# Moving one key eviction from VectorE to ScalarE and signalling used probabilities from TensorE after a completion wait

### What is the reference?

```python
def mla_prompt_attend(q_lat, q_rope, ckv, kr):
    for i in range(T // Q_BLOCK):                      # Q_BLOCK = 128, T = 1024
        lo, hi = i * Q_BLOCK, (i + 1) * Q_BLOCK
        s = latent_scores(q_lat[:, lo:hi], q_rope[:, lo:hi], ckv[:, :hi], kr[:, :hi])
        mask = jnp.arange(hi)[None, :] <= jnp.arange(lo, hi)[:, None]
        p = jax.nn.softmax(jnp.where(mask, s, NEG), axis=-1).astype(ckv.dtype)
        outs.append(jnp.einsum('nhts,nsc->nthc', p, ckv[:, :hi]))
    return jnp.concatenate(outs, axis=1)

def mla_sample_attend(q_lat, q_rope, ckv_new, kr_new, ckv_past, kr_past):
    s_past = latent_scores(q_lat, q_rope, ckv_past, kr_past)   # 8 sequences x 4096 past rows
    s_new = latent_scores(q_lat, q_rope, ckv_new, kr_new)
    p = jax.nn.softmax(jnp.concatenate([s_past, s_new], axis=-1), axis=-1)
    return (jnp.einsum('nhts,nsc->nthc', p[..., :P], ckv_past)
            + jnp.einsum('nhts,nsc->nthc', p[..., P:], ckv_new))
```

### What was edited?

Three things are edited in the attention. TensorE, at the end of `turned(u)`, waits until its own transposes of unit `u` have completed and then increments a new semaphore, `p_used`; ScalarE's `probs` waits on it instead of on the two counters of the transposes. In ScalarE's list `late_turned(u)` moves ahead of `page_probs(d - 1)`. The eviction of the first key fill of each step, `keys_out(d, 0)`, moves from VectorE's list to ScalarE's, where it stands behind `page_probs(d - 1)`. The copy itself is of the same size, 128 x 512.

```diff
@@ ScalarE, probs(u)
                     act.wait_ge(nb_ready, u0 + u + 1)
-                    if u0 + u >= 2:
-                        act.wait_ge(pt_bank[0], u0 + u - 1)
-                        if not small:
-                            act.wait_ge(pt_bank[1], r * TB + u // 2)
+                    act.wait_ge(p_used, u0 + u + 1)
@@ ScalarE, one step
                     ropes_out(d)
                     probs(u + 1)
+                    late_turned(u)
                     if d > 0:
                         page_probs(d - 1)
-                    late_turned(u)
+                    keys_out(d, 0)
                     if u > 0:
                         output(u - 1)
                     keys_out(d, 1)
@@ VectorE, one step
                     turned(u)
-                    keys_out(r, d, 0)
                     if d > 0:
                         low_output(u - 1)
                         page_probs_out(r, d - 1)
@@ TensorE, end of turned(u)
                         ins.then_inc(pt_bank[half], 1)
+                    if small:
+                        pe.wait_ge(pt_bank[0], u0 + u + 1)
+                    else:
+                        pe.wait_ge(pt_bank[1], r * TB + u // 2 + 1)
+                    pe.sem_inc(p_used, 1)
@@ TensorE, before all phases
             pe.sem_inc(ds_ready, 1)
+            pe.sem_inc(p_used, 2)
```

More of the change, by code:

```diff
@@ L439, in trunk @@
             sem, ("os_ready", "os_taken", "own_part", "own_taken", "xs_bank", "xs_ready"))
-        masks_ready, newmask_ready, knew_ready, sw_used = map(
-            sem, ("masks_ready", "newmask_ready", "knew_ready", "sw_used"))
+        masks_ready, newmask_ready, knew_ready, sw_used, p_used = map(
+            sem, ("masks_ready", "newmask_ready", "knew_ready", "sw_used", "p_used"))
         vx_ready, vx_taken, sc_ready, nb_ready, p_ready, pn_ready = map(
```

### What did one profiled run look like?

The page is one execution under the profiler, slowest core; times in us unless marked ns, Lnnn a source line. Parts: engine busy times, 40 slices in busy tenths (PEclk is TensorE's granted clock), DMA queues, the critical chain, the costliest instruction groups (busy, mean ns, idle before and its releaser), DMA issues.

```text
span 3129.9 us, 56124 instructions
## 1 busy us (share of the span) xinstructions
PE 2959.1 (95%) x20941; PEld 2664.2 (85%) x20941; DVE 1060.2 (34%) x2234; ACT 631.8 (20%) x1406; POOL 1045.6 (33%) x1072
## 2 busy tenths in 40 slices
PE   6999999879999999999799999999979999999996
PEld 4899998769999999999785767667559999999995
DVE  4667866230010010202345455454550110101114
ACT  5121222141101101011533232322351101010012
POOL 3000002353333333345643323333264334343343
PEclk8999999989999999999999999999989999999998
DMA  6211111543233211111123223131231111111111
GB/s 242 94 46 42 41 42 64 161 127 119 76 101 121 66 49 42 52 45 43 48 88 91 85 62 95 54 101 46 82 101 41 44 50 45 49 47 41 54 39 63
DMA packets 310707, 226.79 MB, mean 72 GB/s; under 512 B 19203, under 2 KB 298614, under 8 KB 310150
## 3 DMA queue, kind: packets, MB, share of 16 engines
q1 hardware_dynamic: 292626, 204.14, 21.4%
q10 hardware_dynamic: 9716, 11.98, 1.1%
q0 software_dynamic: 8192, 8.40, 0.9%
HBM read 212.30 MB, written 12.17 MB: 72 GB/s over the span
## 4 chain that ended last, share of the span: by engine, by line
PE 89%; ACT 4%; DVE 3%; issue 2%; DMA 1%; POOL 1%; SPq 0%; ACTq 0%; DVEq 0%; POOLq 0%; PEldq 0%
PE bank L2023 23%; PE bank L2025 22%; PE bank L2024 22%; PE bank L2526 3%; PE bank L2448 2%; PE bank L2525 2%; PE bank L2469 2%; PE bank L2559 2%; PE bank L2093 1%; ACT hh L880 1%; ACT htmp L881 1%; PE bank L2247 1%; PE bank L2490 1%; PE bank L2219 1%; PE bank L2549 1%
## 5 line engine op out<-in xcount | busy, mean ns | idle before, releaser
L2023 PE MATMUL bank<-hh,whi 128*128 128x344 f32 (+1 forms) x3468 | 1146.1, 330 | 80.5 <-ACT sil L1076 20.8
L2024 PE MATMUL bank<-hl,whi 128*128 128x344 f32 (+1 forms) x3468 | 1120.3, 323 | 0.0
L2025 PE MATMUL bank<-hh,wlo 128*128 128x344 f32 (+1 forms) x3468 | 1119.3, 323 | 0.0
L2023 PEld LDWEIGHTS bank<-hh,whi 128*128 128x128 f32 x3468 | 661.1, 191 | 123.3 <-issue 84.8
L2024 PEld LDWEIGHTS bank<-hl,whi 128*128 128x128 f32 x3468 | 661.4, 191 | 2.4 <-issue 1.2
L2025 PEld LDWEIGHTS bank<-hh,wlo 128*128 128x128 f32 x3468 | 661.3, 191 | 0.6
L680 POOL CAST whi<-wst 128x1024 fp32r<-128x1024 f32 (+4 forms) x222 | 180.7, 814 | 1060.3 <-PE bank L2025 735.6
L682 POOL TENSOR_TENSOR wlo<-wst,whi 128x1024 fp32r<-128x1024 f32 (+4 forms) x222 | 400.6, 1804 | 17.8
L1695 DVE TENSOR_TENSOR atmp<-sil,bank 128x344 f32<-128x344 f32 x132 | 67.7, 513 | 961.8 <-PE bank L2025 947.7
L2023 PE MATMUL bank<-ahi,whi 128*128 128x344 f32 x1056 | 338.3, 320 | 0.1
L2024 PE MATMUL bank<-alo,whi 128*128 128x344 f32 x1056 | 337.4, 320 | 0.0
(11 more groups left out here) (315 smaller groups left out, 3088.2 us busy)
## 6 DMA issues: line engine op xcount, KB each, us to landing
wst<-in_w_gu SPq DMA_DIRECT2D x88, 512.0 KB
adaw<-in_w_ada SPq DMA_DIRECT2D x40, 1024.0 KB, 5.3
pk<-in_cache_ckv SPq DMA_DIRECT2D x256, 128.0 KB, 2.4
wst<-in_w_in_even SPq DMA_DIRECT2D x28, 512.0 KB
wst<-in_w_down SPq DMA_DIRECT2D x32, 384.0 KB
wst<-in_w_down SPq DMA_DIRECT2D x32, 320.0 KB
adae<-in_w_ada SPq DMA_DIRECT2D x4, 2048.0 KB, 16.1
pr<-in_cache_krope POOLq DMA_DIRECT2D x256, 32.0 KB, 2.0
```

Source lines behind the costliest of these rows:

```text
L2023: mm(out, wh_, xh_, start=start, stop=False)
L2024: mm(out, wh_, xl_, start=False, stop=False)
L2025: return mm(out, wl_, xh_, start=False, stop=stop)
```

### How long did it take before?

| what | value |
|---|---|
| median of three runs | 3132.39 us (3131.65 to 3135.31) |
| profiled execution | 3131.65 us, its span 3129.9 us |
| TensorE matmul (PE) busy | 2959.1 us, 95% of the span |
| VectorE, ScalarE, GpSimd busy | 1060.2, 631.8, 1045.6 us |
| first attention round, 1640 to 1735 us | PE busy 88.85 of 95.00 us, VectorE 53.78, ScalarE 30.22 |
| granted TensorE clock, that round and whole span | 0.98 and 0.973 |
| chain that ended last | PE 89%, ScalarE 4%, VectorE 3% |

### What happened to the run time?

Run time went up by 0.9%.

The changed kernel takes 3163.16 us (median of four runs, 3161.6 to 3165.79) against 3133.85 us for the kernel before, run beside it: a ratio of 1.009, 95% interval 1.0076 to 1.0105, about 28 us slower. Ratios compare fast runs taken beside each other, so they need not be the quotients of the two medians given. The forecast was 3159 us, between 3145 and 3173.

A forecast was written before the change was run, and what follows sets the result against it. The prediction took TensorE to bound the attention, its matmuls busy for 88.85 of 95.00 us in the first round. It summed 3132 + 17 (later key copy) + 10 (completion wait) = 3159 us, between 3145 and 3173.

The forecast's parts named there:

- TensorE bounds the attention, and VectorE's relief is worth nothing: Attention: TensorE's matmuls are busy 88.85 of 95.00 us; removing 0.69 us of VectorE work per step, 32 times, relieves an engine with slack.
- ScalarE's queue is full at that moment, so the key copy ends later: Before the page-probability transposes: behind late_turned and pd, ScalarE's key copy ends near 1690.68, 0.44 us later in the step shown.
- That raise: Same wait: up to 0.95 us where pd was the last releaser, so 0.6 us mixed over steps, 28 times, 17 us.
- the prediction's 23 us of waits for the page probabilities: TensorE's waits for the page probabilities before the change, put at 23 us in all, as room for a possible gain.
- The completion wait behind small units costs 0.31 us each, 10 us: End of turned, small units: nothing covers TensorE's wait for its own matmuls, 32 times 0.31 us, 10 us.
- Behind large units the completion wait hides in the other wait: End of turned, large units: the completion wait falls largely into the page-probability transposes' wait; no separate cost was added.
- The strongest way to a gain: Other TensorE waits vanish and the completion wait hides: about 6 us won, 3126 us; chance of over 0.2% faster 0.05.

### Why was the prediction right, and which terms of its sum were mis-sized?

The main cause of the measured 28 us is the completion wait that TensorE makes on its own transposes before it signals. A step of the attention handles a large and a small unit (a unit is one head and 128 queries), and the step below is the distance between two starts of the transposes of the rope part of the cached keys ("rope transposes"). With the wait and its signal alone the kernel took 3156.73 us, ratio 1.008 to the kernel before, and the step grew from 14.06 to 14.90 us. The move of the key copy to ScalarE is the second cause: with the two eviction lists edited and no wait the kernel took 3143.2 us, ratio 1.0036, and the step grew to 14.53 us. Together the step is 15.06 us. So on top of the moved evictions the wait still costs 0.53 us a step, while on top of the wait the moved evictions cost only 0.16 us.

The six last of the seven such distances in a round grew by 0.94 us on average, 22.6 us in four rounds. With 3.5 us in the four first distances and 2.2 us outside them this makes the 28.3 us that the attention took longer from its first to its last exponential (619.8 to 648.1 us).

**TensorE bounds the attention, and VectorE's relief is worth nothing.** Right. VectorE had 21.0 us less to do. Of the matmuls' waits for VectorE's work in the steps only the small one for the turned page probabilities became shorter, from 1.7 to 1.3 us in all.

**ScalarE's queue is full at that moment, so the key copy ends later.** Right, and almost exact for the step it was read from. The page-probability transposes need `pd`, the page probabilities that ScalarE writes, and a bank that the key copy has to empty first. The prediction took 0.44 us from one step, by adding the lengths that pieces occupy in the queue; the chain of waits measures 0.46 us (2.86 to 3.32 us between the rope and the page-probability transposes). It then raised this to 0.6 us, for steps in which `pd` had been the last releaser and in which it put the loss at up to 0.95 us. That raise failed. With the moved evictions alone, the six later distances of a round grew by 0.32, 0.46, 0.47, 0.45, 0.28 and 0.46 us (15.25, 14.52, 14.53, 14.75, 14.99 and 14.30 us against 14.93, 14.06, 14.06, 14.30, 14.71 and 13.84 us), none by more than 0.47 and 0.41 us on average. The row that named `pd` counted the idle of the weight load, and the row that named the key copy that of the matmul. In the kernel before both stand in front of one and the same group:

```profile
1690.36 0.20 PEld L2479 LDWEIGHTS bank<-ident,pd 128*128 128x128 f32 x2 [0.59 <-ACT pd L1159]
1690.39 0.41 PE L2479 MATMUL bank<-ident,pd 128*128 128x128 f32 x2 [0.43 <-DVE keyt L1785]
```

There are only 32 groups of these transposes, and the two rows count 20 and 24 moments before the change (20 and 28 after), 44 in all, so many moments were counted twice and `pd` did not mark a class of worse steps. For the same reason the prediction's 23 us of waits for the page probabilities is too much. The term was 17 us. The runs give 11 us for it, from 28 times 0.41 us and from the ratio of the moved evictions alone (by the medians it is 8 us).

**The completion wait behind small units costs 0.31 us each, 10 us.** The mechanism was right, the size too low. The 0.31 us was the idle in front of a matmul elsewhere in the kernel, and the profile after shows 0.30 us of idle again (9.7 us in 32). But idle is only part of the loss. Before the change the 14 matmuls that follow, the weighed sum over the values, started 0.22 us after the two transposes had started, and ended 1.95 us after that start. In the changed kernel they start 0.68 us and end 2.48 us after it:

```profile
1681.73 0.38 PE L2549 MATMUL bank<-ident,pp 128*128 128x128 f32 x2
...
1681.85 1.64 PEld L2559 LDWEIGHTS bank<-pt,vv 128*128 128x128 f32 x14
...
1681.95 1.73 PE L2559 MATMUL bank<-pt,vv 128*128 128x128 f32 x14
```

```profile
1699.63 0.38 PE L2546 MATMUL bank<-ident,pp 128*128 128x128 f32 x2
...
1700.28 1.64 PEld L2561 LDWEIGHTS bank<-pt,vv 128*128 128x128 f32 x14 [0.51 <-issue]
...
1700.31 1.80 PE L2561 MATMUL bank<-pt,vv 128*128 128x128 f32 x14 [0.30 <-PE bank L2546]
```

So 0.30 us is idle, 0.16 us is the overlap with the transposes that is lost, and 0.07 us is the longer group; the chain of waits gives 0.54 us for the whole. The first weight load was 0.10 us ahead of its matmul before and is 0.03 us ahead of it now, so it no longer runs ahead as it did. 32 times 0.54 us is 17 us.

**Behind large units the completion wait hides in the other wait.** Right in the changed kernel, and it is why the two parts don't add: 0.54 + 0.46 = 1.00 us in a step. It is true only because ScalarE's chain became the longer one at the same time. With the evictions left as they were, the same wait cost another 0.30 us in this step (0.07 to 0.41 us over the six), by delaying the key fill that VectorE copies.

So 17 + 10 us was forecast and close to 11 + 17 us was measured. That the sum came out within 1 or 2 us is luck: one term was 6 us too high and the other 7 us too low, and the two errors cancel.

The strongest way to a gain that the prediction named, other TensorE waits going away, did not come: apart from the wait that moved to ScalarE, the one for the turned page probabilities (0.4 us shorter) is the only wait of a matmul in the steps that fell by more than 0.1 us. The prediction gave no working for its 6 us.

What of the signal costs is settled as far as the runs reach. A bare wait behind the small units cost 0.32 us a step. Wait and increment behind every unit, with nobody listening, cost exactly as much as the full signal (14.90 us a step), of which 0.54 us is behind the small unit. The increment alone cost nothing (ratio 0.9993, 0.9983 to 1.0003). The reading that fits all three is that the increment can't be issued before the wait is over and holds back what follows, the weight load first; no run shows the issue itself. With the bare wait the 14 matmuls start 0.43 us after the transposes had started, with the increment behind it 0.68 us.

The Trainium skill, "Perfetto Trace Analysis", section "Sequencer-only Instruction (DRAIN, etc)", describes an instruction that only the sequencer executes as one for which the sequencer itself sits out the semaphore wait and fetches the next instruction only afterwards, while the section "Tensor Engine Instruction (MATMUL, LD_WEIGHTS)" lets a matmul or weight load wait in a queue of its own while the sequencer goes on. The traces fit this: 0.54 us with the increment behind the wait, 0.32 us where the row shows the weight load itself waiting. The Trainium skill, "TensorE: Matmul & The Clock Gate", section "Step-by-step: what each phase is for", says that back-to-back matmuls hide each other's drain because the next is already queued; here the overlap of the next group with the transposes is 0.16 us before the change and gone after it.

### What carries over to other kernels?

An engine that bounds a stage should not wait for its own results in order to signal them: let the instruction that produces them count up the semaphore, as the transposes here already did, and let the consumer wait on it. Price such a wait from the whole stretch in the chain of waits, 0.54 us here, and not from the idle in front of one matmul, 0.30 us.

Before an eviction moves to an engine with little work on average, lay out that engine's queue in the microsecond where the bottleneck waits for it. In the first attention round before the change (1640 to 1735 us) ScalarE was busy for 30 of 95 us, and still the copy came 0.46 us later. Behind the copy of the rope transposes it had four pieces ahead of it there: the exponential of the small unit, the copy `pt`, and `drop` and `pd` of the page probabilities.

Idle time in front of a weight load and in front of its matmul can name two releasers for one moment. Such rows should not be added, nor read as two kinds of steps.

### What did the runs show of the hardware that was not expected?

A semaphore increment in TensorE's queue costs nothing measurable between matmuls (64 of them: ratio 0.9993, interval 0.9983 to 1.0003). Behind a wait for TensorE's own last transposes, after a small unit, it raises the price of that wait from 0.32 to 0.54 us. An added wait on one engine can also cost differently depending on what another engine does: behind the large units it was 0.07 to 0.41 us a step with the key copy on VectorE, and nothing with the copy at the end of ScalarE's queue.
